# One more wait ahead of the reload of the residual rows in a hybrid decoder step

**Trace summary.** The page is one execution under the profiler, slowest core; times in us unless marked ns, Lnnn a source line. Parts: engine busy times, 40 slices in busy tenths (PEclk is TensorE's granted clock), DMA queues, the critical chain, the costliest instruction groups (busy, mean ns, idle before and its releaser), DMA issues.

```text
span 1752.9 us, 17601 instructions
## 1 busy us (share of the span) xinstructions
PE 1463.9 (84%) x6988; PEld 647.3 (37%) x6988; DVE 503.5 (29%) x931; ACT 270.9 (15%) x592; POOL 95.6 (5%) x106
## 2 busy tenths in 40 slices
PE   6999999888799999969878878877887788788881
PEld 3445555454344564533222322322232222223320
DVE  2055775354130241433121111212121211212124
ACT  2113235442020230200000000000000000000002
POOL 3100000000000000000000000000000000000002
PEclk9998989989899999969999889988998998899895
DMA  8931220449721156459999999999999999999974
GB/s 297 272 125 48 74 97 13 157 154 322 289 87 71 48 212 230 174 199 429 427 428 427 429 428 428 428 427 428 427 429 426 429 428 427 428 428 427 424 314 177
DMA packets 76053, 521.99 MB, mean 298 GB/s; under 512 B 8434, under 2 KB 8994, under 8 KB 51424
## 3 DMA queue, kind: packets, MB, share of 16 engines
q1 hardware_dynamic: 58112, 468.47, 64.9%
q0 software_dynamic: 14768, 45.98, 8.0%
q10 hardware_dynamic: 3120, 6.82, 1.1%
HBM read 496.98 MB, written 32.11 MB: 302 GB/s over the span
## 4 chain that ended last, share of the span: by engine, by line
PE 47%; DMA 41%; DVE 7%; ACT 2%; issue 2%; SPq 1%; POOL 0%; POOLq 0%; ACTq 0%; DVEq 0%
DMA ring<-w 39%; PE psum L2459 12%; PE psum L1949 10%; PE psum L1937 7%; PE psum L2039 3%; PE psum L2436 3%; PE psum L1922 1%; PE psum L2292 1%; PE psum L2315 1%; DVE ring L1387 1%; DMA ring<-w_in 1%; DMA r_h<-cache_moba_v 1%; PE psum L1965 1%; PE psum L2087 1%; PE psum L1909 1%
## 5 line engine op out<-in xcount | busy, mean ns | idle before, releaser
L2436 PE MATMUL psum<-ring,r_c 128*64 128x512 f32 x1536 | 372.0, 641 | 83.3 <-DMA ring<-w 82.3
L2459 PE MATMUL psum<-ring,r_c 128*64 128x512 f32 x1024 | 260.4, 662 | 88.6 <-DMA ring<-w 76.9
L2436 PEld LDWEIGHTS psum<-ring,r_c 128*64 128x64 f32 x1536 | 120.8, 148 | 331.0 <-issue 214.5
L1852 DVE TENSOR_SCALAR r_c<-r_c 128x512 f32<-128x512 f32 x32 | 13.7, 427 | 751.2 <-ACT r_c L1181 751.2
L2459 PEld LDWEIGHTS psum<-ring,r_c 128*64 128x64 f32 x1024 | 82.4, 151 | 244.6 <-issue 201.9
L1937 PE MATMUL psum<-r_h,ring 128*128 128x512 f32 x320 | 139.1, 595 | 0.0
L1949 PE MATMUL psum<-ring,r_h 128*128 128x512 f32 x256 | 116.8, 617 | 4.5 <-DMA ring<-w_in 4.5
L1854 DVE RECIPROCAL r_c<-r_c 128x512 f32<-128x512 f32 x32 | 107.3, 3353 | 1.1
L1181 ACT ACTIVATE r_c<-psum 128x512 f32<-128x512 f32 x32 | 19.1, 597 | 540.7 <-PE psum L2436 540.7
L1937 PEld LDWEIGHTS psum<-r_h,ring 128*128 128x128 f32 x320 | 60.6, 191 | 75.6 <-issue 75.6
L784 POOL DMA_INDIRECT out_rows<-r_c,maskd x32 | 31.7, 990 | 897.5 <-ACT r_c L1191 897.5
(11 more groups left out here) (350 smaller groups left out, 1312.0 us busy)
## 6 DMA issues: line engine op xcount, KB each, us to landing
ring<-w SPq DMA_DIRECT2D x160, 2048.0 KB, 22.9
r_h<-w SPq DMA_DIRECT2D x16, 2048.0 KB, 28.1
r_mix<-w SPq DMA_DIRECT2D x16, 2048.0 KB, 29.8
ring<-w_in SPq DMA_DIRECT2D x7, 2048.0 KB, 14.1
out_rows<-zeros POOLq DMA_DIRECT2D x3, 4096.0 KB, 21.5
ring<-cache_mem_v SPq DMA_DIRECT2D x8, 1024.0 KB, 8.7
ring<-cache_mem_k POOLq DMA_DIRECT2D x8, 1024.0 KB, 7.9
ring<-cache_moba_v SPq DMA_DIRECT2D x24, 256.0 KB, 6.1
```

What stands on the lines that cost most here:

```text
L2436: ins = pe.matmul(psum[2 + 2 * u + m][CAP * half:CAP * (half + 1), :], xT[:, k, CAP * u:CAP * (u + 1)], moe_place(2 * q + m, u)[:, kk, 512 ...
L2459: ins = pe.matmul(psum[7][CAP * half:CAP * (half + 1), :], heT[u][:, k % 4, CAP * (k // 4):CAP * (k // 4 + 1)], moe_place(4 + q, u)[:, kk, ...
```

**Timings so far.**

| | us |
|---|---|
| median of 3 runs | 1750.27 (1748.96 to 1756.33) |
| the profiled execution: its own time | 1754.96 |
| the profiled execution: its span | 1752.9 |
| TensorE busy | 1463.9 (84%) |
| VectorE busy | 503.5 (29%) |
| chain that ended last: TensorE | 47% |
| chain that ended last: DMA | 41%, of which 39% expert weights into `ring` |

**Task.**

```python
h = rmsnorm(x); proj = h @ w_in                       # 1024 x 3584
o   = hgrn2(...)                                      # 4 heads of 128, recurrent state
att = moba(...)                                       # 8 heads of 64; sample rows: keys/values from paged caches
x = x + concat(o, att) @ w_out                        # residual add: needs x again
x = x + cross_attn(rmsnorm(x), mem_k, mem_v)
x = x + hmoe(rmsnorm(x))                              # 32 experts, w1, w3, w2 of 1024 x 1024 each
y = rmsnorm(x)
```

**Change tried.** GpSimd's program waits for one more semaphore ahead of the reload: `v_in` counts 16 for every page of values that has landed, NPG is 4 pages for each request and NB is 8 requests, so it waits for all 32 pages. Nothing else differs.

```diff
             J.wait_filled(pool, "KT", NB - 1, 3)
             pool.wait_ge(out_s0, 16)
+            pool.wait_ge(v_in, 16 * NPG * NB)
             pool.dma_start(xr[:, 0:NT, :], x_rows).then_inc(xr_in, 16)
             pool.dma_start(xr[0:NS, NT, :], x_samp).then_inc(xr_in, 16)
             J.wait_filled(pool, "Os", 1)
```

**Estimate beforehand.** The prediction put TensorE on the chain that sets the end, waiting 6.35 us for the last value page, at most 5.9 us winnable. It summed 1750.3 - 5.5 = 1744.8 us; no range was given, only a slower case of about 1756 us.

**After the run.** New time over old: 0.9964, so close to no change.

| | before | after |
|---|---|---|
| median, us | 1750.17 (1748.23 to 1756.33, 14 runs) | 1743.31 (1740.84 to 1749.29, 14 runs) |
| ratio to before | | 0.9964, 95% interval 0.9953 to 0.9974 |
| the profiled execution: own time, span, us | 1754.96, 1752.9 | 1742.44, 1740.4 |
| TensorE busy, us | 1463.9 | 1455.1 |

The change makes the kernel 0.36% faster: by the interval 4.6 to 8.2 us of 1750.17, 6.3 us at the ratio itself. The two profiled spans differ by 12.5 us, twice that.

The account below looks back on a forecast made before the run.

Parts of the forecast that it names:

- The size of the wait taken away: At TensorE's 6.35 us wait for the last value page: pages land about 5 to 6 us sooner, 5.5 us won.
- the copy of the turned probabilities: Ahead of the second group's value matmuls: TensorE can't start before this copy ends at 445.74, so at most 5.9 us won.
- The reload's landing: Residual rows ahead of the first projection tile: reload starts near 446, takes its old 12.9 us, lands near 459, needed near 460.4.
- the strongest way to a slower kernel: At the projection: reload takes twice 12.9 us, lands near 472, holds VectorE and TensorE about 11.5 us; about 1756 us total.
- Everything after shifts with it: From the projection on, experts' weights included: all is released by TensorE's progress and shifts, so the 5.5 us gain holds.
- the clock only as something that could add to the gain: After the shorter wait: only a quicker clock could add; faster by over 0.5% needs 8.8 us, more than the wait.
- The sum: Whole kernel: 1750.3 - 5.5 = 1744.8 us.

**Why the prediction was right, and where a step of it was off.**

**The main cause.** The reload's 2.1 MB no longer share the DMA engines with the value pages for which TensorE waits ahead of the second group's value matmuls (`sample_out(1)`). TensorE stood still there for 6.35 and 6.76 us in two traces of before and for 0.64 and 0.68 us in two of after. With the late reload kept and the same bytes sent early as well, the wait was 6.21 us and the time 1750.32 us, a ratio of 1.0001 to before. With half of the prompt rows early the wait was 3.07 us and the ratio 0.9981, against 0.9964 for the change. One run doesn't fit this series: with all prompt rows early, but not the sample rows, the wait was 5.51 us and yet the ratio 0.9977. In its trace 1.0 us was won at `sample_out(1)` and 2.8 us between the projection and the second half of the queries, where TensorE's clock did not fall as it had before. So the early transfer is shown to be the cause of the wait, and the whole of it early takes the whole gain away; how much of the wait arrives at the end depends on the clock as well.

**The size of the wait taken away: right.** The prediction let the pages land 5 to 6 us sooner and TensorE start 5.5 us sooner, held back only by the copy of the turned probabilities. Counted from the start of the first group's value matmuls (`sample_out(0)`), `sample_out(1)` starts 5.6 us sooner (29.5 against 23.9 us, means of two traces each), and ScalarE's copy of those probabilities is what releases it. The prediction took VectorE's copy for the bound, ending at 445.74 in the trace before; ScalarE's, in the same trace, ends 0.2 us later:

```profile
445.34 0.60 ACT L827 ACTIVATE r_c<-psum 128x512 f32<-128x512 f32 x1 [1.54 <-PE psum L2183]
```

From its request to its landing the last page took 13.75 and 13.94 us before and 13.95 us with all of the reload early; 12.68 us with the prompt rows alone early; 10.19 us with half of them. After the change it took 7.6 us in both traces, so the pages came about 6.2 us sooner, a little more than predicted. Each early MB of prompt rows cost the pages about 2.5 us (7.6, 10.19 and 12.68 us with none, one and two). The DMA rate of this stretch hardly changes, 399 GB/s before and 388 after in the 8 us from the request for the second block of the projection's weights `w_out`: the reload took a share of it, it didn't lower the sum. The Trainium skill, page "DMA: Bandwidth & Descriptors", section "Queues, rings and completion order", says that each DMA engine takes turns between the queues for which it has work. The traces agree: before, the reload on GpSimd's queue (12.9 us) and the last page on SyncE's (13.75 us) advanced together, and the page took 7.6 us once the reload was out of its way.

**The reload's landing: mis-sized, with no effect.** The prediction gave it its old 12.9 us and just enough time before VectorE's first add of the projection to the residual rows. The prompt rows took 8.8 and 9.2 us in the two traces of after. The add waits for the sample rows too; the prediction left them out, and they land later, at 449.3 in the first trace (10.3 us from their request at 438.95), 4.8 us ahead of that add at 454.06. That add can come later still without cost to TensorE: with the reload put behind the whole attention, the first add started 8.8 us later than in the kernel after and the projection ended at 507.94 us, against 507.95 with the change. That is also why the strongest way to a slower kernel, rows that come so late that TensorE is held, did not come about.

**"Everything after shifts with it": this step failed in its detail.** The prediction let the 5.5 us arrive at the end unchanged. The lead of after over before, as means of two traces each, is 5.6 us at `sample_out(1)`, 4.5 at the start of the projection, 7.3 at the second half of the queries, 5.7 at the second projection, 4.3 at the experts and 4.6 at the end. The lead moves because TensorE's granted clock falls to half, 1.2 GHz, in other places. First, `sample_out(1)` itself. Windows that hold it, of the kernel before and of the kernel after (window, length, busy us and count of PE, PEld, DVE, ACT and POOL, granted clock, DMA share, GB/s):

```profile
451.70:458.80 7.10, 7.10 (x34) 1.62 (x34) 0.00 (x0) 0.00 (x0) 0.00 (x0) 0.63 0.48 178
```

```profile
438.59:446.80 8.21, 8.21 (x35) 1.86 (x35) 0.00 (x0) 0.00 (x0) 0.89 (x2) 0.55 0.98 363
```

The same matmuls take 7.1 us before and 8.2 after, at 0.63 and 0.55 of full clock: before, the clock had fallen within the long wait (0.55 on average from 446.25 to 450.25 us) and rose again sooner within the matmuls; after, it fell while TensorE waited for the softmax (0.65 from 434.49 to 438.49). The second traces of both show the same cost, 6.9 us before and 8.0 after; in that of after the clock fell only as these matmuls began (1.00 until 446.36 us, 0.63 in the 1.64 us from there). Then, between projection and queries, the gain grows. The windows of before and of after around the turning of the normed rows (20 us each, not the very same instructions):

```profile
518.25:538.25 20.00, 16.21 (x109) 10.14 (x108) 5.92 (x12) 3.31 (x7) 0.54 (x1) 0.83 0.38 132
```

```profile
510.49:530.49 20.00, 17.88 (x112) 9.61 (x113) 3.52 (x7) 2.07 (x4) 0.54 (x1) 1.00 0.31 117
```

And in the chain of waits of before and of after:

```profile
524.90 1.76 PE psum L1909 x8
526.66 0.83 issue
527.50 3.64 PE psum L1922 x64
```

```profile
512.88 0.67 PE psum L1910 x4
...
514.80 1.96 PE psum L1923 x64
```

The 64 small matmuls take 3.64 us at half clock and 1.96 at full. TensorE's gaps ahead of them are alike in both (1.68 and 1.28 us). The clock fell there in both traces of before and stayed up in both of after. Later the change loses: the last matmuls of the memory attention take 3.64 us before and 5.27 after (granted clock 1.00 and 0.68 over them), the first expert's 64 matmuls 15.82 and 16.78 (0.88 and 0.83). The second traces agree: 3.64 and 5.33 us, 15.55 and 16.97. Chain of waits of before, then of after:

```profile
665.67 3.64 PE psum L2333 x32
...
770.59 15.82 PE psum L2436 x64
```

```profile
650.85 5.27 PE psum L2334 x32
...
757.74 16.78 PE psum L2437 x64
```

The prediction thought of the clock only as something that could add to the gain; it added in one place (2.8 us) and took in three (1.1, 1.6 and 1.4 us). That most of this cancels (2.8 against 4.1 us), so that the end comes near the 5.5 us of the prediction, is luck.

**The sum.** 1744.8 us was predicted with a gain of 5.5; measured were 1743.31 and, by the ratio, 6.3 us (4.6 to 8.2). The traces hold 4.6 us from `sample_out(0)` to the end. The rest, about 1.7 us, isn't found; it lies within the interval. It may lie ahead of the change, where the two programs have the same work and where the traces show 422.4 and 416.2 us before, 414.4 and 422.7 after. In all eight traces at hand, of these two kernels and of their variants, this part is either long (422.4 to 422.7 us, whatever the kernel) or short; the short ones are 414.4 us in both kernels that send the whole reload behind the pages and 416.2 and 416.7 us in two that send prompt rows early. Two against two can't tell that from chance. Why the clock falls where it does stays open, too.

**What to carry to other kernels.**

A transfer that nobody needs soon, on another queue, takes its share from the one that the critical engine waits for; here each MB cost about 2.5 us. A wait for the landing of the urgent transfer, put ahead of the patient one, gives that back, if the patient one has slack: read how long before its first use it lands, and whether that first use itself is on the chain. A gain at one wait is not the gain at the end: count from a common event in both traces and follow the lead stage by stage.

**What the hardware showed that was not expected.**

Two executions of the kernel before differed by 6.2 us in their first 420 us, with a granted clock of 0.95 and 0.97 in the first 400; two of the kernel after differed by 8.3 us there, with 0.98 and 0.95. Subtracting the two profiled spans would have given 12.5 us for a change worth 6.3.

The falls of TensorE's clock behind the change repeated within a program and moved with the program: in two of two traces the fall ahead of the queries was there before and missing after, and the one in the memory attention missing before and there after.

The sample rows' 128 KB seem dear: the last page took 12.68 us with the prompt rows alone early and 13.75, 13.94 and 13.95 (mean 13.88) in the three traces where they went early too. That is 1.2 us for a sixteenth of the prompt rows' bytes, whereas a whole MB cost about 2.5. It rests on one trace without them, and it was not tried by itself.
